# Second expert product of 384 columns instead of 416, with the whole last prompt tile taken by gathered rows

### What does this kernel compute?

```python
s1 = jnp.einsum('tpd,pnd->tpn', q[:, :, 0], pk1); s2 = jnp.einsum('tpd,pnd->tpn', q[:, :, 1], pk2)
v1, i1 = lax.top_k(s1, 16); v2, i2 = lax.top_k(s2, 16)              # 8 heads, 128 keys each
cand = (v1[..., :, None] + v2[..., None, :]).reshape(..., 256)
cidx = (i1[..., :, None] * 128 + i2[..., None, :]).reshape(..., 256)
sc, pos = lax.top_k(cand, 16)
e = jnp.take_along_axis(cidx, pos, axis=-1)                         # 128 of 16384 experts for a token
gate = jax.nn.softmax(sc, axis=-1)
act = jax.nn.gelu(jnp.einsum('tpkd,td->tpk', u_tab[e], h), approximate=False)
out = jnp.einsum('tpk,tpkd->td', gate * act, v_tab[e])              # model width 1024
```

### What was edited?

ND goes from 416 to 384, so that the dense part is the first three prompt tiles whole (NTD = 3), and five batches of 32 tokens instead of four go by gathered rows: NROWS goes from 128 to 160, and the gathered activations from 128 to 160. The fourth prompt tile's gates are no longer scattered, and the packing of its 32 dense rows falls away: 384 scatters instead of 416. There are six row buffers instead of four, in a place that is free before the second product, so the wait for the end of the first product goes. DVE takes rows from tile 13 to tile 122 (before: 14 to 118). In POOL's order, one row is preceded by one or, every other time, two gathered activations, until these are all issued (before: one).

```diff
-ND = 416
+ND = 384
+NTD = ND // P
 NCHUNK = ND // CTOK
-ROWS3 = ND - (NT - 2) * P
-PACK = P // ROWS3
-SLOTS_OF = (TOPK,) * (NT - 2) + (TOPK // PACK,)
-BATCH_ROW = tuple(range(ROWS3, P, NG)) + (0,)
-NB = len(BATCH_ROW)
-SPARSE = [(slice(max(at, ROWS3), 2 * at), NT - 2) for at in (P // 4, P // 2) if 2 * at > ROWS3] + [(slice(0, NG), NT - 1)]
+BATCH_OF = tuple((0, row) for row in range(0, P, NG)) + ((1, 0),)
+NB = len(BATCH_OF)
+SPARSE = ((slice(0, P), NT - 2, 0), (slice(0, NG), NT - 1, 1))
...
-VROWS = 4
+VROWS = 6
 NROWS = NB * STEPS
-ROW_FROM = 14
-ROW_EVERY = (KEYS - 10 - ROW_FROM) / NROWS
+ROW_FROM = 13
+ROW_EVERY = (KEYS - 6 - ROW_FROM) / NROWS
...
-            CELLS = [(p, t, k) for p in range(PH) for t in range(NT - 1) for k in range(SLOTS_OF[t])]
-
-            def pack(p):
...
+            CELLS = [(p, t, k) for p in range(PH) for t in range(NTD) for k in range(TOPK)]
...
             pool.wait_ge(shuf_landed, 16 * KG * 3 * NB)
-            pool.wait_ge(unit_done, 4 + 2 * (NPQ + KEYS))
             for n in range(VROWS):
                 gather_row(n)
             for j in range(GROUP):
                 pool.wait_ge(act_stored[j], 16 + 16 * (KEYS // GROUP))
             for j in range(STEPS):
                 gather_activation(0, j)
             cells = [(b, j) for b in range(1, NB) for j in range(STEPS)]
             for n in range(VROWS, NROWS):
-                if cells:
-                    gather_activation(*cells.pop(0))
+                for _ in range(1 + n % 2):
+                    if cells:
+                        gather_activation(*cells.pop(0))
                 gather_row(n)
```

More of the change, by code:

```diff
@@ L229, in encoder_step @@
         zero_ready, zero_landed = sem("zero_ready"), sem("zero_landed")
-        scattered = [sem(f"scattered{t}") for t in range(NT - 1)]
+        scattered = [sem(f"scattered{t}") for t in range(NTD)]
         act_stored = [sem(f"act_stored{j}") for j in range(GROUP)]
@@ L240, in encoder_step @@
         sact_landed = [sem(f"sact_landed{b}") for b in range(NB)]
-        packed = sem("packed")
         row_landed = [sem(f"row_landed{p}") for p in range(VROWS)]
@@ L319, in encoder_step @@
         same = ret.place("same", [P, TOPK * (PH - 1) * TOPK])
-        more = ret.place("more", [P, NT - 1, TOPK])
+        more = ret.place("more", [P, NTD, TOPK])
         scr = ret.place("scr", [P, TOPK * TOPK])
@@ L339, in encoder_step @@
         cell = ret.place("cell", [P, PH, NT, TOPK])
-        total = ret.place("total", [P, PH, NT - 1, TOPK])
+        total = ret.place("total", [P, PH, NTD, TOPK])
         assert ret.end <= ZEROS_AT
-        picked = Plan(nc, plan.start_of["sq"])
+        picked = Plan(nc, ret.start_of["pk"])
         es = picked.place("es", [P, PH, TOPK])
-        eu = picked.place("eu", [P, P], U32)
-        au = picked.place("au", [P, P], U32)
+        eu = picked.place("eu", [P, 2, P], U32)
+        au = picked.place("au", [P, 2, P], U32)
         eidx = picked.place("eidx", [P, NB, STEPS], U32)
         aidx = picked.place("aidx", [P, NB, STEPS], U32)
-        gk_of = picked.place("gk_of", [P, P])
+        gk_of = picked.place("gk_of", [P, 2, P])
         gk = picked.place("gk", [P, NB, STEPS])
         sact = picked.place("sact", [P, NB, STEPS])
-        assert picked.end <= plan.start_of["sq_sum"]
-        after_hs = Plan(nc, plan.end)
-        vrow = after_hs.place("vrow", [P, VROWS, D])
+        assert picked.end <= ret.start_of["hit"]
+        rows_at = Plan(nc, ret.start_of["hit"])
+        vrow = rows_at.place("vrow", [P, VROWS, D])
+        assert rows_at.end <= ret.start_of["gidx"]
+        after_hs = Plan(nc, halves.start_of["u_hi"] - 4 * NB * D)
         acc = after_hs.place("acc", [P, NB, D])
@@ L367, in encoder_step @@
         wf = late.place("wf", [P, 2, ND])
-        assert late.end <= late_at + 56 * 1024
+        assert late.end <= picked.start_of["es"]
         table_of_gates = d["gates"].rearrange("c p g k -> (c p g k)")
@@ L374, in encoder_step @@
         yT = over_h.place("yT", [P, C, T])
-        over_h.end = max(over_h.end, after_hs.start_of["acc"])
         diag = over_h.place("diag", [P, TP // P, P])
@@ L678, in _ @@
                 first_tile(last, j, d["v"], 0, False)
-            for t in range(NT - 1):
-                sp.wait_ge(scattered[t], 16 * PH * SLOTS_OF[t])
+            for t in range(NTD):
+                sp.wait_ge(scattered[t], 16 * PH * TOPK)
             for j in range(GROUP):
@@ L790, in scatter @@
                         pool.wait_ge(head_ready, p + 1)
-                        pack(p)
-                    if t == NT - 2:
-                        pool.wait_ge(packed, 16 * 2 * (PACK - 1) * (p + 1))
                     if p:
-                        pool.wait_ge(scattered[t], 16 * SLOTS_OF[t] * p)
-                    before = p * (NT - 1) + t - 2
+                        pool.wait_ge(scattered[t], 16 * TOPK * p)
+                    before = p * NTD + t - 2
                     if before >= 0:
-                        q, r = before // (NT - 1), before % (NT - 1)
-                        pool.wait_ge(scattered[r], 16 * SLOTS_OF[r] * (q + 1))
+                        pool.wait_ge(scattered[before % NTD], 16 * TOPK * (before // NTD + 1))
                 pool.indirect_dma_start(
@@ L842, in _ @@
                 to, src = slice(NG * k, NG * k + NG), slice(STEPS * k, STEPS * k + STEPS)
-                for b, row in enumerate(BATCH_ROW):
+                for b, (of, row) in enumerate(BATCH_OF):
                     rows = slice(row, row + NG)
-                    pool.dma_start(eidx[to, b], eu[rows, src]).then_inc(shuf_landed, 16)
-                    pool.dma_start(gk[to, b], gk_of[rows, src]).then_inc(shuf_landed, 16)
-                    pool.dma_start(aidx[to, b], au[rows, src]).then_inc(shuf_landed, 16)
+                    pool.dma_start(eidx[to, b], eu[rows, of, src]).then_inc(shuf_landed, 16)
+                    pool.dma_start(gk[to, b], gk_of[rows, of, src]).then_inc(shuf_landed, 16)
+                    pool.dma_start(aidx[to, b], au[rows, of, src]).then_inc(shuf_landed, 16)
             pool.wait_ge(shuf_landed, 16 * KG * 3 * NB)
-            pool.wait_ge(unit_done, 4 + 2 * (NPQ + KEYS))
             for n in range(VROWS):
@@ L2124, in gates_of @@
                     if not p:
-                        step.link(dve.tensor_copy(total[:, p], gate[:, p, 0:NT - 1]))
+                        step.link(dve.tensor_copy(total[:, p], gate[:, p, 0:NTD]))
                     else:
@@ L2136, in gates_of @@
                             yield 3 * (0.27 * p + 0.1)
-                        step.link(dve.tensor_tensor(total[:, p], gate[:, p, 0:NT - 1], more[:], ALU.add))
+                        step.link(dve.tensor_tensor(total[:, p], gate[:, p, 0:NTD], more[:], ALU.add))
                     dve.sem_inc(head_ready, 1)
@@ L2164, in _ @@
             step.restart()
-            for rows, t in SPARSE:
+            for rows, t, of in SPARSE:
                 step.link(dve.tensor_copy(es[rows], cell[rows, :, t]))
                 ef = es[rows].rearrange("p h k -> p (h k)")
-                step.link(dve.tensor_copy(eu[rows], ef))
+                step.link(dve.tensor_copy(eu[rows, of], ef))
                 step.link(dve.tensor_scalar(ef, ef, float(T), float(t * P), ALU.mult, ALU.add))
                 step.link(dve.tensor_scalar(ef, ef, number[rows], None, ALU.add))
-                step.link(dve.tensor_copy(au[rows], ef))
+                step.link(dve.tensor_copy(au[rows, of], ef))
             dve.tensor_reduce(fold[:], ident[:].rearrange("p (k t) -> p t k", t=NG), AX_X, ALU.add)
@@ L2175, in _ @@
             finished(waiting)
-            for rows, t in SPARSE:
-                step.link(dve.tensor_copy(gk_of[rows].rearrange("p (h k) -> p h k", h=PH), gate[rows, :, t]))
+            for rows, t, of in SPARSE:
+                step.link(dve.tensor_copy(gk_of[rows, of].rearrange("p (h k) -> p h k", h=PH), gate[rows, :, t]))
             dve.sem_inc(samp_ready, 1)
```

### What does the profiler show before the change?

How to read it: one execution, slowest core, us unless ns; L and a number is a source line. 1 busy time by engine, 2 the same in 40 slices (tenths; PEclk the granted TensorE clock), 3 DMA queues, 4 the chain that set the end, 5 groups by cost and what they waited for, 6 DMA issues and landing times.

```text
span 2098.3 us, 38564 instructions
## 1 busy us (share of the span) xinstructions
PE 2010.6 (96%) x13924; PEld 1959.6 (93%) x13924; DVE 1333.7 (64%) x2431; ACT 795.9 (38%) x1337; POOL 1053.5 (50%) x861
## 2 busy tenths in 40 slices
PE   5999997987999999999999999999999999999998
PEld 4898896987998899999999999999999999999997
DVE  6443444433379779899999932122368788887864
ACT  5334434422333543443444433333333333333332
POOL 3222122412332677678778877820367676765300
PEclk9999998998999999999999999999999999999997
DMA  5644622221165244444444344443879999999971
GB/s 194 193 147 131 192 92 78 73 71 57 61 201 170 80 134 129 137 135 130 135 136 131 133 138 129 134 140 130 306 241 357 338 364 350 360 346 361 333 264 43
DMA packets 185568, 381.70 MB, mean 182 GB/s; under 512 B 33792, under 2 KB 103584, under 8 KB 185376
## 3 DMA queue, kind: packets, MB, share of 16 engines
q1 hardware_dynamic: 146592, 313.30, 44.0%
q0 software_dynamic: 38912, 67.66, 9.3%
HBM read 310.44 MB, written 70.21 MB: 181 GB/s over the span
## 4 chain that ended last, share of the span: by engine, by line
PE 92%; DVE 3%; ACT 2%; issue 1%; DMA 1%; POOL 0%; DVEq 0%; SPq 0%; ACTq 0%
PE bank L887 28%; PE bank L889 28%; PE bank L888 27%; PE bank L960 1%; PE bank L1268 1%; PE bank L1169 1%; PE bank L951 1%; PE bank L1197 1%; DVE rmo L1934 1%; PE bank L1005 1%; PE bank L974 1%; DMA wring<-in_v 0%; DVE sq_sum L1783 0%; DVE mixedT L1812 0%; PE bank L1335 0%
## 5 line engine op out<-in xcount | busy, mean ns | idle before, releaser
L887 PE MATMUL bank<-h_hi,u_hi 128*128 128x272 f32 x3136 | 915.8, 292 | 33.0 <-DVE h_lo L1806 8.8
L889 PE MATMUL bank<-h_hi,u_lo 128*128 128x272 f32 x3136 | 911.3, 291 | 0.0
L888 PE MATMUL bank<-h_lo,u_hi 128*128 128x272 f32 x3136 | 905.8, 289 | 0.0
L887 PEld LDWEIGHTS bank<-h_hi,u_hi 128*128 128x128 f32 x3136 | 594.6, 190 | 41.8 <-issue 15.2
L888 PEld LDWEIGHTS bank<-h_lo,u_hi 128*128 128x128 f32 x3136 | 595.2, 190 | 0.6
L889 PEld LDWEIGHTS bank<-h_hi,u_lo 128*128 128x128 f32 x3136 | 593.6, 189 | 0.0
L800 POOL DMA_INDIRECT scratch_gates<-total,gidx x416 | 477.8, 1149 | 126.0 <-issue 125.7
L2057 DVE TENSOR_TENSOR u_lo<-wring,u_hi 128x1024 fp32r<-128x1024 f32 x252 | 307.5, 1221 | 207.7 <-ACT u_hi L1659 204.7
L720 POOL TENSOR_TENSOR u_lo<-wring,u_hi 128x1024 fp32r<-128x1024 f32 x72 | 178.5, 2479 | 486.1 <-ACT u_hi L1392 401.4
L1659 ACT ACTIVATE u_hi<-wring 128x1024 fp32r<-128x1024 f32 x271 | 286.2, 1056 | 357.2 <-PE bank L889 336.5
L887 PE MATMUL bank<-w_hi,u_hi 128*128 128x416 f32 x1016 | 358.7, 353 | 0.0
(11 more groups left out here) (278 smaller groups left out, 1760.0 us busy)
## 6 DMA issues: line engine op xcount, KB each, us to landing
wring<-in_u SPq DMA_DIRECT2D x128, 512.0 KB, 3.9
wring<-in_v SPq DMA_DIRECT2D x128, 512.0 KB, 5.5
scratch_act<-actb SPq DMA_DIRECT2D x128, 272.0 KB, 2.1
scratch_gates<-zeros SPq DMA_DIRECT2D x64, 416.0 KB, 5.0
a<-scratch_act SPq DMA_DIRECT2D x32, 832.0 KB, 7.7
g<-scratch_gates SPq DMA_DIRECT2D x32, 832.0 KB, 10.5
wring<-in_w_in SPq DMA_DIRECT2D x28, 512.0 KB, 4.7
wring<-in_w_x SPq DMA_DIRECT2D x24, 512.0 KB, 4.2
```

Source lines behind the costliest of these rows:

```text
L887: pe.matmul(out, whi, xhi, start=first, stop=False)
L888: pe.matmul(out, whi, xlo, start=False, stop=False)
L889: return pe.matmul(out, wlo, xhi, start=False, stop=last)
```

### What were the times without the change?

| | before |
|---|---|
| device time, median of 3 (lowest to highest) | 2100.55 us (2098.74 to 2101.66) |
| profiled execution: its time; its span | 2100.14 us; 2098.3 us |
| PE busy | 2010.6 us (96%), granted clock 0.984 |
| DVE busy | 1333.7 us (64%) |
| POOL busy | 1053.5 us (50%) |
| ACT busy | 795.9 us (38%) |
| chain that ended last | PE 92% |
| DMA, mean over the span | 182 GB/s |

### What happened to the run time?

Change in run time: +1.7%.

The changed kernel takes 2136.18 us (median of 4, 2133.59 to 2141.41) against 2099.72 us for the kernel before, timed beside it: ratio 1.0174, 95% interval 1.0161 to 1.0187. It is 36 us slower. The span of the profiled execution is 2131.8 us.

What follows compares the result with a forecast made beforehand. GpSimd's gathers were taken to outweigh TensorE's 43 us saving: row 91 landed near 1881 us, 53 tiles took 222 us to 2103, then 7 us for DMA and VectorE and 30 us of end: about 2140 us, range 2112 to 2172.

Steps and rivals of the forecast that it cites:

- 55 us were forecast: Second product, tile 75: before the change TensorE reached this tile some 55 us sooner.
- TensorE sets the pace: Second product: 384 columns take an estimated 0.174 us a matmul, so a 24-matmul tile goes from 4.51 to 4.18 us.
- this saves about 43 us by itself: Second product: the shorter matmuls would save about 43 us over 128 tiles.
- GpSimd can't keep up: Second product: 1.5 activations and a row cost GpSimd 3.9 us, while VectorE wants a row every 2.85 us.
- the first batch's 32 activations: GpSimd's first gathers for the second product: they start near 1497 us and end near 1545.
- The two terms together: GpSimd's gathers: 32 first activations from 1497 to 1545 us, then 128 activations and 86 rows in about 332 us, to 1877.
- row 91: Second product: the row used at tile 75, said to have landed near 1881 us.
- 53 tiles follow in 222 us: End of the second product: the other 52 tiles and TensorE's lag of about one, at 4.18 us, reach 2103 us.
- 7 more for DMA and VectorE: Tiles after row 91: 7 us allowed because DMA needs 4.55 us a tile and VectorE is nearly full.
- DMA's ceiling: Late second product: about 1.65 MB a tile at 362 GB/s, the rate seen at a share of 0.99.
- the end takes about 30 us: After the last tiles of the second product: an end of about 30 us stays as before.
- the 32 scatters saved lie in idle time: Before the second product: the scatters saved fall in GpSimd's idle time.

### Why was the prediction right?

The main cause is GpSimd's gathers and the order in which it issues them. With three gathered activations for every two rows, a row costs GpSimd 3.8 us, while VectorE, at TensorE's new pace, needs one every 2.85 us. Without the 128 gathered activations of batches 1 to 4, with all 160 rows and their additions kept, the kernel took 2065.5 us instead of 2136.2: they cost 71 us, and without them the change gains 34 us on the 2099.4 us of before. With one activation ahead of each row instead of one or two, and nothing else changed, it took 2104.4 us: 32 of the 71 us are the new order alone.

The loss arises where the forecast put it. In the changed kernel VectorE readied tile 75 of the second product (counted from 0) 45 us later than before, at 1868 us against 1824; 55 us were forecast. The 52 tiles behind it took 221 us and not 233, which gave 12 us back.

Step by step:

- That TensorE sets the pace and a matmul of 384 columns takes 0.174 us, so that a tile goes from 4.51 to 4.18 us: right where rows don't hold it up. 290 matmuls started in 50 us late in the changed kernel, 0.1724 us each, and 579 in 100 us, ahead of most rows, with the later activations left out.
- That this saves about 43 us by itself: too high by some 9. With the later activations left out, 34 us came back. There the DMA engines moved 384 to 397 GB/s at a busy share of 1.02 to 1.03, ScalarE waited 119 us in all for tiles of v, and 552 to 572 matmuls started in 100 us instead of 579.
- That GpSimd can't keep up, at 3.9 us for a row with its activations: right, 3.8 us. In the trace after, GpSimd's two gathers and their issue make up 99% of the chain of waits between 1545 and 1866 us, GpSimd waits for nothing in it, and VectorE waits 84.6 us for rows.
- That the first batch's 32 activations run from 1497 to 1545 us and the others are out by 1877: the first ran from 1496 to 1540, 1.38 us each and not 1.5, and the last of the others went out at 1865 us. These gathers cost 1.52 us each and not 1.5 for an activation and 1.65 for a row. The two terms together were some 11 us too long. (The forecast named 86 rows for these 332 us; they hold 85.)
- That row 91, which falls at tile 75, is then used near 1881, and that 53 tiles follow in 222 us and 7 more for DMA and VectorE: it was used at 1872, and the first finished bank of the product was read at 2105.7, 233 us later. So the extra was 11 us. The 7 us were not worked out: by the forecast's own 4.55 us of DMA for a tile against 4.18, the 47 tiles that still took rows would have cost 17 us. Its 1.65 MB for a tile was a little low too: with the later activations left out 156.6 MB were moved for 92 tiles, 1.70 MB each. The tiles of v are 20% of the chain of waits between 1866 and 2085 us. With half of each row's bytes the kernel took 2128.8 us, 7 us less, though the last activation went out 3 us later.
- That DMA's ceiling is the 362 GB/s that a busy share of 0.99 showed before: wrong as a ceiling. The changed kernel moved 400 GB/s between 2000 and 2050 us. The Trainium skill (DMA: Bandwidth & Descriptors, Bandwidth) gives 435 GB/s for the ports on this path and, on the memory side, about 358 GB/s for each core when both cores of a pair stream. The trace lies between: 391 GB/s as the mean of 1600 to 2000 us with the later activations left out, so with one core at work the lower figure does not bind.
- That the end takes about 30 us: 26 from the first finished bank to the end of the span. That the 32 scatters saved lie in idle time: right, GpSimd waited 137.4 us ahead of its first gathered activation, where it had waited 114.7 us ahead of its first row.

That the forecast of 2140 us lies within 4 us of the measured 2136.2 is in part luck. Row 91 was taken 9 us too late, the tiles behind it 4 us too short and the end 4 us too long, so that errors of both signs cancel in part; and the profiled execution, at 2133.6 us, was the fastest of the four.

Two rivals are excluded for the stretch from 1545 to 1866 us: the bytes of 160 rows on the DMA engines, and their additions on VectorE. With half of each row's bytes the DMA share of this stretch fell from 0.89 to 0.72, and the last activation still went out at 1868 us (1865 in the changed kernel). The additions fit: with the later activations left out, VectorE was 87 to 92% busy with them and its other work and held TensorE up for 5.9 us.

A large part of the cost is the order of the gathers and not their number. With one activation ahead of each row, the same gathers and the same bytes, the kernel took 2104.4 us; with two, 2147.0 us in one execution. The earlier the activations stand, the further the rows fall behind while they last, and later little catches up, since the tiles left then go at the pace of TensorE and DMA. One for each row is not free either: VectorE then waited 45 us, in four places, for the last activations of the batches, which that order sends out behind rows of the same batch.

GpSimd has little to spare in any order. Before row 128, the first of the last batch, it must issue all 128 later activations and 122 rows; at 1.52 us each this is an estimated 380 us. With the later activations left out, VectorE went from row 0 to row 128 in 377 us (1545.8 to 1922.8). So an order that sends each batch's activations out just in time might keep most of the 34 us, but none was tried: that the 39 us between 2104.4 and 2065.5 are also a matter of order is argued, not shown.

### What carries over to other kernels?

Where one engine issues two kinds of work for one consumer, put its cost per unit, in the order in which it issues them, beside the consumer's pace at each stretch and up to each deadline, not over the whole stage: an engine whose time would just do in all still stalls the consumer where its order is front-loaded. A change that makes the pacing engine faster and moves work to gathers raises the demand on the issuer from both sides. Before such a change, the time for which the issuer waits for the consumer (here GpSimd for VectorE, 115 us) shows the slack there is to spend. The loss is then read as the time at which the last unit of the slow mix goes out, plus the rest at the normal pace.

### What did the runs show of the hardware?

- Where GpSimd issued gathers without a wait, a gather's cost on it did not depend on its bytes. Between 1545 and 1866 us of the changed kernel one element for each of 128 partitions took 1221 ns and one row of 4 KB for each took 1215 ns, each with 0.30 us of issue ahead; with rows of half the bytes a row took 1252 ns in this stretch. The Trainium skill (Perfetto Trace Analysis, DMA Instruction — SWDGE (GPSIMD)) says that such a span ends when the descriptors are generated and leaves the transfer out. The half-size rows agree: their bytes halved and the span did not shrink. Where GpSimd waited for VectorE between rows, the spans were longer: 1367 ns in the kernel before (1500 to 2000 us) and 1451 ns with the later activations left out (1500 to 2100 us). No run shows why.
- While TensorE waited for rows, its granted clock fell to a mean of 0.90 to 0.93 between 1600 and 1900 us, a mix of its two levels (1.2 and 2.4 GHz), and it was 1.00, the upper one, between 2000 and 2050 us. In the stretch up to 1866 us that cost nothing that the chain of waits shows, since GpSimd set the pace there.
- A busy share of 0.99 of the DMA engines did not mean that they could move no more: the kernel before moved 362 GB/s at 0.99, the changed one 400 GB/s at 1.04.
